# Reordering the output projection of cross attention by column halves, with the fifth expert buffer moved

## Chip, cores, metric

The kernel runs on one core of a Trainium2 chip. The metric is device time in microseconds of one execution; lower is better. A core has five instruction streams that run side by side and meet only at semaphores: TensorE (PE in the profile; its weight loads are PEld), VectorE (DVE), ScalarE (ACT), GpSimd (POOL) and SyncE (SP), which here does nothing but issue transfers. Sixteen DMA engines move the data.

## What is computed

One layer of a streaming encoder on x (512 tokens by 1024 channels, float32):

```python
h = rmsnorm(x, norm_mix_g);  x = x + parallel_mixers(h, ...)          # attention and DeltaNet
h = rmsnorm(x, norm_x_g);    m = rmsnorm(mem, norm_mem_g)
x = x + memory_cross_attention(h, m, w_cq, w_ck, w_cv, w_co)          # 4 heads of 128, 256 memory tokens
h = rmsnorm(x, norm_ffn_g);  x = x + hierarchical_moe(h, ...)         # 4 groups of 8 experts, 2 of them per token
return rmsnorm(x, norm_final_g)
```

In cross attention `o` is 512 by 512 and the last step is `o @ w_co`, with `w_co` 512 by 1024. In the mixture every one of the 32 experts has a gate and an up matrix (1024 by 256) and a down matrix (256 by 1024), 3 MiB in all, 96 MiB for the 32. Each is used for the tokens that chose it (64 slots per expert).

## The kernel before

Tokens lie in four tiles of 128. The work up to the experts is cut into jobs, each one group of matmuls into one of eight PSUM banks. `job_order` returns the list, and each engine walks through the same list and emits only its own part of each job; so the list fixes the order on every engine. TensorE raises one counter after each job (`job_done` waits for it), and `job_empty` waits until a job's bank has been emptied. The jobs near the change, t being the token tile:

- ("xp", t, hp): TensorE transposes the attention probabilities of two heads; ScalarE copies them out.
- ("xv", t): probabilities times values. ScalarE writes the rounded high part of the result to `h_hi`, VectorE the rest to `h_lo`.
- ("co", t, n): the output projection of tile t, columns 512n to 512n+511: twelve 128 by 512 matmuls (high by high, high by low, low by high for four blocks). VectorE adds the bank to the residual `xres`. After n = 1, ScalarE squares the whole row of `xres` and sums it, and GpSimd makes the inverse root of six small operations.
- ("hT", "ffn", t, q): four transposes of half of `xres` tile t; ScalarE copies them out (for the very last one, VectorE).
- ("rt", t): the router, 16 small matmuls. VectorE then picks the group and the two experts in some twelve small operations, of which the next to last (`oh[2]`) raises `oh_ready`; ScalarE writes the normed rows and a DMA stores them to `h_rows` in memory, from which the experts gather.
- ("pos", t): the rank of each token in its expert's list; it waits for `oh_ready` of tile t. VectorE makes the slot masks from it. Ahead of ("pos", 3) stand three filler matmuls.
- ("g0", t), ("ls",), ("most",): the first expert's rows gathered by matmuls, the lists of all experts, the largest count. ("g0", 0) comes directly after the last projection.

The end of the list before is, tile by tile: co(0,0), co(0,1), xp(3), xv2, hT 0, co(1,0), co(1,1), rt0, xv3, hT 1, co(2,0), co(2,1), rt1, pos0, hT 2, co(3,0), pos1, rt2, hT(3,0), co(3,1), g0 0, hT(3,1), pos2, rt3, g0 1, pos3, g0 2, ls, g0 3, most.

The split weights of a projection lie in `w_high` and `w_low`, two slots each; the two column halves of `w_co` are the last two chunks and take different slots.

After the jobs come the experts. Six buffers of 3 MiB (`UNROLL`) hold their weights, three transfers of 1 MiB each (`load_part(b, i)` with i = 0 gate, 1 up, 2 down). Buffers 0 to 4 lie in `arena`, whose upper half is the same memory as `h_hi`, `h_lo`, `w_high` and `w_low`; buffer 5 is the ring that held earlier weights. Before the change buffer 4 covers both slots of `w_high` and one of `w_low`. SP asks for the first six experts as soon as the memory is free, in its own fixed order; from the seventh on, it waits for the gate and up parts of two buffers earlier to have landed, and then for the product that read the buffer last:

```python
sp.wait_ge(w_loaded[(b - 2) % UNROLL], i * 32 + (32 if b >= 2 else 0))
sp.sem_inc(loading, 1)
sp.wait_ge(gu_done, i * UNROLL + (b + 1 - UNROLL))
```

An expert on TensorE: `gate_up` (line 1363, 64 small matmuls), the turning of the next expert's rows (line 1350), a transpose of the hidden rows (line 1385) and `down_rows` (line 1373, 8 matmuls).

Of the kernel before, what the change touches and what calls it, by code (L numbers as in the profile page):

```python
# [34 lines left out]
T = 512  # L35
NT = T // P
D = 1024
# [24 lines left out]
UNROLL = 6  # L62
EW = 2 * KD * FE + 2 * D
# [52 lines left out]
def pieces_after(job):  # L116

    k = job[0]
    if k in ("tA", "tk", "tAT", "tv"):
        return 1  # L120
    if k in ("P", "PX") and job[1] % 2:
        return 1 if job[2] < 5 else 2
    return 2 if k in ("u", "S") or job == ("w", 1) else 0


def job_order():

    jobs = [("vec",)] + [("hT", "mix", t, q) for t in range(NT) for q in range(2)]
    jobs += [("z", 0, 0), ("z", 0, 1), ("conv", 0)]
    for i in range(1, 12):  # L130
        if i == 4:
            jobs.append(("bias",))
        jobs.append(("conv", i))
        if i >= 3 and i - 3 < 8:
            jobs.append(("ss", i - 3))
    jobs += [("ab_k",), ("z", 1, 0), ("ab",), ("z", 1, 1), ("gcum",)]
    jobs += [("ak",), ("av",)] + [("aq", j) for j in range(4)]

    def chunk_pair(a, b):
        out = []  # L140
        for kind in ("G", "kk", "qk", "tA", "tk", "tAT", "tv"):
            out += [(kind, a), (kind, b)]
        for n in range(1, len(LEVELS)):
            out += [("P", a, n), ("P", b, n)]
            for c in (a, b):
                out.append(("PX", c, n))
        out += [("w", c) for c in (a, b) if c]
        for c in (a, b):
            out += [("u", c)] + [("o1", c)] * (c > 0) + [("S", c)] * (c < NT - 1) + [("o2", c)]
        return out  # L150

    delta = chunk_pair(0, 1) + chunk_pair(2, 3)
    pieces = [("gp", f, kk) if kk < KD - 1 else ("ga", f) for f in range(8) for kk in range(KD)]
    for job in delta:
        jobs.append(job)
        for _ in range(pieces_after(job)):
            jobs += pieces[:1]
            pieces = pieces[1:]
    jobs += pieces
    sc = [[("sc", t, 0), ("sc", t, 2), ("sc", t, 1), ("sc", t, 3)] for t in range(NT)]  # L160
    pt = [[("pt", t, g) for g in range(4 if t else 2)] for t in range(NT)]
    jobs += sc[0] + [("gb", 0)] + sc[1] + [("gb", 1), ("gb", 2)] + pt[0] + sc[2] + [("gb", 3), ("pv", 0)]
    jobs += pt[1] + sc[3] + [("gb", 4)] + [("ty", c) for c in range(NT)] + [("pv", 1)] + pt[2] + [("gb", 5), ("pv", 2), ("gb", 6)]
    jobs += pt[3] + [("gb", 7), ("pv", 3)]
    jobs += [("hT", "mem", t, q) for t in range(NM) for q in range(2)]
    jobs += [("cv", 0), ("cv", 1)]
    for half in range(2):
        jobs += [(k, f) for k in ("ub", "ua") for f in range(4 * half, 4 * half + 4)]
    jobs += [(k, n, t) for n in range(2) for k in ("wp", "wo") for t in range(NT)]
    turn = [[("hT", "x", t, q) for q in range(2)] for t in range(NT)]  # L170
    jobs += turn[0] + turn[1] + [("ck", 0)] + turn[2] + turn[3] + [("ck", 1)]

    for hp in range(2):
        jobs += [("cq", 2 * hp)] + [("xp", t, 0) for t in range(2)] * hp + [("cq", 2 * hp + 1)] + [("xs", t, hp) for t in range(NT)]
    jobs += [("xp", 0, 1), ("xp", 1, 1)]
    tail = [("xv", 0), ("xp", 2), ("xv", 1), ("co", 0), ("xp", 3), ("xv", 2), ("T", 0), ("co", 1), ("rt", 0),
            ("xv", 3), ("T", 1), ("co", 2), ("rt", 1), ("pos", 0), ("T", 2)]
    for stage, t in tail:
        if stage in ("xv", "rt", "pos"):
            jobs.append((stage, t))  # L180
        else:
            jobs += [("hT", "ffn", t, q) if stage == "T" else (stage, t, q) for q in range(2)]
    jobs += [("co", 3, 0), ("pos", 1), ("rt", 2), ("hT", "ffn", 3, 0), ("co", 3, 1), ("g0", 0), ("hT", "ffn", 3, 1), ("pos", 2), ("rt", 3)]
    jobs += [("g0", 1), ("pos", 3), ("g0", 2), ("ls",), ("g0", 3), ("most",)]
    return jobs

# [7 lines left out]


FILL = {("pos", NT - 1): 3, "turned": 2}
LAST_TURN = ("hT", "ffn", NT - 1, 1)


# [10 lines left out]
def emptied_by(job):  # L210

    if job[0] in PARTIAL:
        return None
    if job == LAST_TURN:
        return "dve"
# [33 lines left out]
def program(nc, x, mem, rel_bias_table, norm_mix_g, w_in, a_sink, b_conv_w, b_A_log, b_dt_bias, b_norm_g,  # L249
            w_up_a, w_up_b, w_out, norm_x_g, norm_mem_g, w_cq, w_ck, w_cv, w_co, norm_ffn_g,  # L250
            w_group_router, b_group_router, w_expert_router, b_expert_router,
            w_exp_gate, w_exp_up, w_exp_down, norm_final_g, consts, dest_ids, pad_list, out):
    jobs = job_order()
    at = {job: n for n, job in enumerate(jobs)}
    nth = {}
# [63 lines left out]
    with ExitStack() as ctx:  # L319
        def sb(name, shape, dt=F32):  # L320
            return ctx.enter_context(nc.sbuf_tensor(name, shape, dt))

        def sem(name):
            return ctx.enter_context(nc.semaphore(name))
# [6 lines left out]
        hT = sb("hT", [P, KD, T])  # L331
# [3 lines left out]
        ring = sb("ring", [P, RING, CHUNK_W])  # L335
# [4 lines left out]
        rt = sb("rt", [P, 1280])  # L340
        arena_words = 32768
# [63 lines left out]
        first_at = rows[:, 0, 0:NT * CAP].rearrange("p (t s) -> p t s", t=NT)  # L405
        x_turned = [r.rearrange("p (k t) -> p k t", k=KD) for r in x_row]
        probT = [rows[:, n, :].rearrange("p (h m t) -> p h m t", h=X_HEADS, m=NM) for n in range(2)]
        gain_out = arena[:, arena_words - D:arena_words]

        cut = cutter(hT[:, :, :].rearrange("p k t -> p (k t)"), KD * T)  # L410
        xg = cut(DEEP * D, "p (b d) -> p b d", b=DEEP)[0:CAP]
# [115 lines left out]
        turned, turned_sb = sem("turned"), sem("turned_sb")  # L527
# [38 lines left out]
        def job_done(eng, job):  # L566

            eng.wait_ge(done, at[job] + 1)

        def job_empty(eng, job):  # L570

            eng.wait_ge(emptied[emptied_by(job)], nth[job])
# [37 lines left out]
        def bank_of(job):  # L610
            return bank[:, bank_index[job], :]
# [11 lines left out]
        def zs_of(job):  # L623

            _, n, tp = job
            return zs[:, 2 * tp:2 * tp + 2, 2 * n:2 * n + 2, :].rearrange("p t h d -> p t (h d)")
# [77 lines left out]

        def expert_parts(b):

            w = arena[:, b * EW:(b + 1) * EW] if b < UNROLL - 1 else ring[:, :, :].rearrange("p r w -> p (r w)")
            return [w[:, 0:KD * FE].rearrange("p (k f) -> p k f", k=KD),
                    w[:, KD * FE:2 * KD * FE].rearrange("p (k f) -> p k f", k=KD),
                    w[:, 2 * KD * FE:EW].rearrange("p (k n) -> p k n", k=2)]  # L710

        def expert_sources(e):
            pick = bass.ds(e, 1) if not isinstance(e, int) else slice(e, e + 1)
            return [w_exp_gate[0, pick].rearrange("o (p k) f -> (o p) k f", k=KD),
                    w_exp_up[0, pick].rearrange("o (p k) f -> (o p) k f", k=KD),
                    w_exp_down[0, pick].rearrange("o (k p) n -> (o p) k n", p=P)]

        @block.sync
        def _(sp):
# [3 lines left out]
            def load_part(b, i):  # L723
                source = expert_sources(b)[i]
                if b == 0 and i < 2:
                    source = (w_exp_gate, w_exp_up)[i][0, 0].rearrange("(k p) f -> p k f", p=P)
                sp.dma_start(expert_parts(b)[i], source).then_inc(down_loaded[b] if i == 2 else w_loaded[b], 16)
# [47 lines left out]
            load_part(2, 0)  # L775
            job_done(sp, ("xv", NT - 1))
            load_part(2, 1)
            job_done(sp, ("co", NT - 1, 1))
            load_part(2, 2)
            load_part(3, 1)  # L780
            sp.wait_ge(last_hrow_out, 16)
            for i in range(3):
                load_part(4, i)

            def load_expert(i, b):
                parts, sources = expert_parts(b), expert_sources(i * UNROLL + b)
# [38 lines left out]
        @block.gpsimd  # L825
        def _(pool):
            after, _, _, _ = steps(pool, step["pool"])

            after(pool.memset(w_ab[:, :, 8:32], 0.0), ab_clear)
# [183 lines left out]
        def _(pe):  # L1013
# [314 lines left out]
            for n, job in enumerate(jobs):  # L1328
                if before_in_bank[job] and before_in_bank[job][0] not in PARTIAL:
                    job_empty(pe, before_in_bank[job])  # L1330
                if job[0] == "sc" and job[2] < 2:
                    continue
                for _ in range(FILL.get(job, 0)):
                    pe.matmul(bank_of(job)[:, 0:256], ident, cst[:, 0:256], start=True, stop=True)
# [3 lines left out]
            job_empty(pe, spare)  # L1338
            for _ in range(FILL["turned"]):
                pe.matmul(bank_of(spare)[:, 0:256], ident, cst[:, 0:256], start=True, stop=True)  # L1340
# [93 lines left out]
        def _(act):  # L1434
# [51 lines left out]
            for n, job in enumerate(jobs):  # L1486
# [133 lines left out]
                if k == "co" and c == 1:  # L1620
# [6 lines left out]
                    if t == NT - 1:  # L1627
                        act.wait_ge(ffn_rstd, NT)
                        copy(normed_row[t], xres[:, t, :], hrow_ready, scale=rstd[:, 10 + t:11 + t])
                        act.dma_start(h_rows[t * P:(t + 1) * P, :], normed_row[t]).then_inc(last_hrow_out, 16)  # L1630
                if job[:2] == ("hT", "ffn") and job != LAST_TURN:
                    _, _, t, q = job
# [52 lines left out]
        def _(dve):  # L1685
# [50 lines left out]
            for job in jobs:  # L1736
# [27 lines left out]
                if k == "bias":  # L1764
                    after(nc.vector.tensor_copy(bias_f[0:A_HEADS, :], o[0:A_HEADS, 0:BIAS_W]), biasf_ready)
                    tell(e)
                if job == LAST_TURN:
                    after(nc.vector.tensor_copy(x_turned[NT - 1][:, 4:KD, :], oh4), e)
# [335 lines left out]
```

## Time and profile before

| | before |
|---|---|
| time, median of 3 runs | 867.97 us (867.77 to 870.35) |
| the profiled execution | 867.52 us, of which 865.7 us is the span |
| TensorE busy | 792.1 us, 91% of the span |
| VectorE, ScalarE, GpSimd busy | 351.9, 241.5, 292.8 us |
| moved by DMA | 162.77 MB, mean 188 GB/s |
| mean granted TensorE clock | 0.982 of full speed |

The span is the time between the first and the last instruction of the trace; 1.8 us of the execution lie around it. All times in the rows below count from the start of the span. A busy TensorE is not one at its peak, since matmuls overlap, so in the rows the distance from one start to the next tells the cost, not the duration.

### The profile page before, as it was taken

What the parts mean: (1) busy time and instruction counts of PE and PEld (TensorE: products, weight loads), DVE (VectorE), ACT (ScalarE), POOL (GpSimd) and SP (SyncE); (2) the same over time, 40 slices, a digit from 0 to 9 for tenths busy, and PEclk for the clock granted to TensorE, in tenths of its full rate; (3) what the DMA queues carried; (4) which work ended last, traced back from release to release, by engine and by line L of the source; (5) the groups of instructions that cost most, each with busy time, mean ns of one, the idle gap of its engine ahead of it and who ended that gap; (6) DMA issues with size and microseconds to landing.
All of it is one profiled execution on the core that took longest, in us unless ns stands there. A gap on an engine that the chain in (4) does not pass through costs nothing.

```text
span 865.7 us, 14886 instructions
## 1 busy us (share of the span) xinstructions
PE 792.1 (91%) x5813; PEld 643.7 (74%) x5813; DVE 351.9 (41%) x756; ACT 241.5 (28%) x418; POOL 292.8 (34%) x263
## 2 busy tenths in 40 slices
PE   5999999899899989999998998998999999987783
PEld 5888798788788866778886876887777777765541
DVE  6388760563573672236613512363222222212115
ACT  5333242111321657522222545330111111110102
POOL 3723444432332234032443245252333333332110
PEclk9999999999999998999999899989999999999998
DMA  9845504202201250356477282648999999999946
GB/s 251 161 97 108 113 10 98 49 1 50 50 19 33 49 145 1 70 117 187 91 155 207 50 243 97 268 170 323 387 384 385 390 389 390 385 391 389 397 171 249
DMA packets 73230, 162.77 MB, mean 188 GB/s; under 512 B 18834, under 2 KB 46306, under 8 KB 65240
## 3 DMA queue, kind: packets, MB, share of 16 engines
q1 hardware_dynamic: 65712, 150.66, 54.8%
q0 software_dynamic: 5472, 9.82, 3.4%
q10 hardware_dynamic: 1992, 1.55, 0.9%
q8 instruction: 36, 0.59, 0.3%
q14 instruction: 18, 0.15, 0.1%
HBM read 157.31 MB, written 13.04 MB: 197 GB/s over the span
## 4 chain that ended last, share of the span: by engine, by line
PE 56%; DMA 24%; DVE 8%; issue 5%; ACT 4%; POOL 2%; SPq 1%; ACTq 0%; DVEq 0%; POOLq 0%
PE bank L1019 14%; DMA arena<-in_w_exp_up 14%; PE bank L1026 11%; PE bank L1028 11%; PE bank L1027 11%; DMA ring<-in_w_exp_up 8%; PE bank L1363 3%; PE bank L1373 1%; PE bank L1320 1%; DVE arena L1755 1%; DMA ring<-in_w_cq 1%; PE bank L1229 1%; DMA arena<-y_half 1%; ACT w_high L1438 1%; DVE hT L1772 1%
## 5 line engine op out<-in xcount | busy, mean ns | idle before, releaser
L1026 PE MATMUL bank<-h_hi,w_high 128*128 128x512 f32 x296 | 123.9, 419 | 2.3 <-DVEq L561 2.0
L839 POOL TENSOR_TENSOR ring_low<-ring,w_high 128x2048 fp32r<-128x2048 f32 (+1 forms) x16 | 71.4, 4459 | 149.9 <-ACT w_high L1438 133.2
L1027 PE MATMUL bank<-h_lo,w_high 128*128 128x512 f32 x296 | 116.9, 395 | 0.0
L1363 PEld LDWEIGHTS bank<-arena,hT 128*64 128x64 f32 x1728 | 96.6, 136 | 26.4 <-issue 23.5
L1363 PE MATMUL bank<-arena,hT 128*64 128x128 f32 x1728 | 100.7, 274 | 9.4 <-DMA arena<-in_w_exp_up 8.5
L839 POOL TENSOR_TENSOR w_low<-ring,w_high 128x2048 fp32r<-128x2048 f32 x14 | 64.5, 4610 | 74.6 <-ACT w_high L1438 62.5
L2025 DVE SCALAR_TENSOR_TENSOR rt<-rt,bank 128x128 f32<-128x128 f32 x32 | 9.2, 288 | 175.4 <-ACT rt L1650 173.7
L1438 ACT ACTIVATE w_high<-ring 128x2048 fp32r<-128x2048 f32 (+1 forms) x32 | 58.8, 1838 | 62.8 <-PE bank L1028 31.2
L1026 PEld LDWEIGHTS bank<-h_hi,w_high 128*128 128x128 f32 x296 | 56.6, 191 | 15.2 <-DVEq L561 2.3
L1028 PE MATMUL bank<-h_hi,ring_low 128*128 128x512 f32 x168 | 67.1, 399 | 0.0
L1027 PEld LDWEIGHTS bank<-h_lo,w_high 128*128 128x128 f32 x296 | 56.6, 191 | 9.7
L1373 PE MATMUL bank<-arena,rt 128*64 128x512 f32 x216 | 52.3, 605 | 10.4 <-DVE rt L2029 10.4
L950 POOL DMA_INDIRECT y_half<-rows,cst x32 | 32.7, 1021 | 79.3 <-ACT rows L1654 78.4
L1026 PE MATMUL bank<-w_high,h_hi 128*128 128x512 f32 (+1 forms) x144 | 51.8, 360 | 0.5 <-ACT w_high L1438 0.5
L1028 PE MATMUL bank<-w_high,h_lo 128*128 128x512 f32 (+1 forms) x144 | 51.0, 354 | 0.0
L1028 PE MATMUL bank<-h_hi,w_low 128*128 128x512 f32 x128 | 50.0, 390 | 0.0
L1654 ACT ACTIVATE rows<-bank 128x512 f32<-128x512 f32 x32 | 19.1, 598 | 109.3 <-PE bank L1373 109.3
L1027 PE MATMUL bank<-w_low,h_hi 128*128 128x512 f32 (+1 forms) x128 | 44.8, 350 | 0.0
L1650 ACT ACTIVATE rt<-bank 128x128 f32<-128x128 f32 x32 | 8.9, 278 | 107.9 <-PE bank L1363 107.9
L945 POOL DMA_INDIRECT hT<-h_rows,rt x31 | 30.4, 981 | 24.6 <-POOL rt L940 24.6
L1028 PEld LDWEIGHTS bank<-h_hi,ring_low 128*128 128x128 f32 x168 | 32.2, 192 | 7.7
L1438 ACT ACTIVATE arena<-bank 128x512 f32<-128x512 f32 (+1 forms) x39 | 23.3, 597 | 47.5 <-PE bank L1028 32.2
(312 smaller groups left out, 1412.7 us busy)
## 6 DMA issues: line engine op xcount, KB each, us to landing
arena<-in_w_exp_gate SPq DMA_DIRECT2D x27, 1024.0 KB
arena<-in_w_exp_up SPq DMA_DIRECT2D x27, 1024.0 KB
arena<-in_w_exp_down SPq DMA_DIRECT2D x27, 1024.0 KB
ring<-in_w_in SPq DMA_DIRECT2D x33, 512.0 KB, 6.4
ring<-in_w_exp_gate SPq DMA_DIRECT2D x5, 1024.0 KB
ring<-in_w_exp_up SPq DMA_DIRECT2D x5, 1024.0 KB
ring<-in_w_exp_down SPq DMA_DIRECT2D x5, 1024.0 KB
xres<-in_x SPq DMA_DIRECT2D x8, 512.0 KB, 7.2
```

The costliest lines, as they stand in the source:

```text
L839: after(pool.tensor_tensor(low, full, high, ALU.subtract), w_lo)
L945: pool.indirect_dma_start(out=xg[:, b % DEEP, :], out_offset=None, in_=h_rows, in_offset=bass.IndirectOffsetOnAxis(ap=idx[b][0:CAP, :], ax ...
L950: pool.indirect_dma_start(out=y_half, out_offset=bass.IndirectOffsetOnAxis(ap=at_y, axis=0), in_=ysb[:, y, :], in_offset=None, bounds_chec ...
L1019: ins = pe.matmul(o, l, r, start=(n == 0), stop=(n == len(pairs) - 1))
L1026: pe.matmul(o, l_hi, r_hi, start=(n == 0), stop=False)
L1027: pe.matmul(o, l_hi, r_lo, start=False, stop=False)
L1028: ins = pe.matmul(o, l_lo, r_hi, start=False, stop=(n == count - 1))
L1363: ins = pe.matmul(bank[CAP * half:CAP * half + CAP, 1, P * n:P * n + P], xgT[:, x, kk, :], w[:, kk, P * half:P * half + P], start=(kk == 0 ...
L1373: ins = pe.matmul(bank[CAP * half:CAP * half + CAP, o, :], hidT[:, CAP * kk:CAP * kk + CAP], down[:, kk, 512 * half:512 * half + 512], sta ...
L1438: after(nc.scalar.activation(o, i, ACT.Copy, scale=scale), s)
L1654: nc.scalar.activation(ysb[:, y, :], bank[:, 4 + b % 2, :], ACT.Copy).then_inc(y_sb, 1)
L2025: nc.vector.scalar_tensor_tensor(out=gated, in0=gate_th, scalar=1.0, in1=bank[:, 1, 0:P], op0=ALU.add, op1=ALU.mult).then_inc(step["dve"], 1)
```

## The change

No operation is added or removed. Three things move.

The order of the jobs: the first column halves of tiles 0, 1 and 2 are done as soon as their inputs are there, with xv3 among them; then co(0,1) and co(3,0); then hT 0, co(1,1), rt0, hT 1, co(2,1), rt1, pos0, hT 2, hT(3,0), pos1, rt2, co(3,1). From co(3,1) on the list is the old one.

The place of buffer 4: from the end of buffer 3 to the end of the arena, 2048 words further up. It now covers one slot of `w_high` (that of the first column half) and both slots of `w_low`. The row of final gains goes into the gap before it.

The asking: parts 0 and 2 of buffer 4 lie where the weights of the first column half were, and SP asks for them once co(3,0) is done, ahead of parts (2,2) and (3,1). Part 1 of buffer 4 is asked for where all three were, behind the landing of the last rows in `h_rows`.

```diff
-    tail = [("xv", 0), ("xp", 2), ("xv", 1), ("co", 0), ("xp", 3), ("xv", 2), ("T", 0), ("co", 1), ("rt", 0),
-            ("xv", 3), ("T", 1), ("co", 2), ("rt", 1), ("pos", 0), ("T", 2)]
...
-    jobs += [("co", 3, 0), ("pos", 1), ("rt", 2), ("hT", "ffn", 3, 0), ("co", 3, 1), ("g0", 0), ("hT", "ffn", 3, 1), ("pos", 2), ("rt", 3)]
+    turned = [[("hT", "ffn", t, q) for q in range(2)] for t in range(NT)]
+    jobs += [("xv", 0), ("xp", 2, 0), ("xp", 2, 1), ("xv", 1), ("co", 0, 0), ("xp", 3, 0), ("xp", 3, 1), ("xv", 2), ("co", 1, 0), ("xv", 3), ("co", 2, 0)]
+    jobs += [("co", 0, 1), ("co", 3, 0)] + turned[0] + [("co", 1, 1), ("rt", 0)] + turned[1] + [("co", 2, 1), ("rt", 1), ("pos", 0)] + turned[2]
+    jobs += [("hT", "ffn", 3, 0), ("pos", 1), ("rt", 2), ("co", 3, 1), ("g0", 0), ("hT", "ffn", 3, 1), ("pos", 2), ("rt", 3)]
...
+CO_PARTS = (0, 2)
...
-        gain_out = arena[:, arena_words - D:arena_words]
+        gain_out = arena[:, 4 * EW:4 * EW + D]
...
-            w = arena[:, b * EW:(b + 1) * EW] if b < UNROLL - 1 else ring[:, :, :].rearrange("p r w -> p (r w)")
+            at_word = b * EW if b < UNROLL - 2 else arena_words - EW
+            w = arena[:, at_word:at_word + EW] if b < UNROLL - 1 else ring[:, :, :].rearrange("p r w -> p (r w)")
...
             job_done(sp, ("xv", NT - 1))
             load_part(2, 1)
+            job_done(sp, ("co", NT - 1, 0))
+            for i in CO_PARTS:
+                load_part(4, i)
             job_done(sp, ("co", NT - 1, 1))
             load_part(2, 2)
             load_part(3, 1)
             sp.wait_ge(last_hrow_out, 16)
             for i in range(3):
-                load_part(4, i)
+                if i not in CO_PARTS:
+                    load_part(4, i)
```

## Rows read from the trace of the kernel before

**Rows 1.** The page, the span in 40 slices of 21.6 us.

```profile
GB/s 251 161 97 108 113 10 98 49 1 50 50 19 33 49 145 1 70 117 187 91 155 207 50 243 97 268 170 323 387 384 385 390 389 390 385 391 389 397 171 249
```

**Rows 2.** Chain that ended last: start us, length us, what.

```profile
633.80 16.43 DMA ring<-in_w_exp_up
...
828.90 3.78 PE bank L1363 x64
```

**Rows 3.** Waits of SP's queue: us in total, times, longest.

```profile
SPq L792 <- PE bank L1363: 16.3, 6, 5.0
```

**Rows 4.** Timeline of SP's queue: start us, us, line, transfer.

```profile
585.54 0.33 SPq L727 DMA_DIRECT2D arena<-in_w_exp_gate  x1
...
595.10 0.36 SPq L792 DMA_DIRECT2D arena<-in_w_exp_gate  x1
...
604.57 0.34 SPq L792 DMA_DIRECT2D arena<-in_w_exp_gate  x1
...
611.77 0.33 SPq L792 DMA_DIRECT2D arena<-in_w_exp_gate  x1
```

**Rows 5.** Stretches of 1 us: busy PE, PEld, DVE, ACT, POOL, PEclk, DMA share, GB/s.

```profile
586.00:587.00 1.00, 1.00 (x10) 0.98 (x9) 0.89 (x4) 0.00 (x0) 0.00 (x0) 1.00 0.88 131
...
594.00:595.00 1.00, 0.94 (x18) 0.69 (x13) 0.00 (x0) 0.00 (x0) 0.51 (x1) 1.00 1.02 410
595.00:596.00 1.00, 0.00 (x0) 0.00 (x0) 0.53 (x2) 0.28 (x1) 0.45 (x1) 1.00 0.82 160
```

**Rows 6.** Timeline of TensorE and VectorE between router tile 1 and projection (3,1).

```profile
564.03 1.07 PE L1066 MATMUL bank<-cst,xres 128*128 128x128 f32 x8
564.11 0.22 DVE L1965 SCALAR_TENSOR_TENSOR rt<-bank,tiny,rt 128x4 f32<-128x4 f32 x1 [1.05 <-PE bank L1019]
...
564.86 0.48 PE L1026 MATMUL bank<-w_high,h_hi 128*128 128x512 f32 x1
...
566.93 0.25 DVE L1980 SCALAR_TENSOR_TENSOR rt<-cst,rt 128x32 f32<-128x32 f32 x1
...
567.71 0.53 PE L1019 MATMUL bank<-rt,cst 128*128 128x32 f32 x4
...
568.08 1.95 PE L1019 MATMUL bank<-rt,hT 128*128 128x36 f32 x16
...
568.66 0.69 DVE L1958 TENSOR_TENSOR xres<-xres,bank 128x512 f32<-128x512 f32 x1
...
569.86 0.63 PE L1066 MATMUL bank<-cst,xres 128*128 128x128 f32 x4
...
570.60 0.22 DVE L1965 SCALAR_TENSOR_TENSOR rt<-bank,tiny,rt 128x4 f32<-128x4 f32 x1
...
574.12 0.69 DVE L1958 TENSOR_TENSOR xres<-xres,bank 128x512 f32<-128x512 f32 x1
```

**Rows 7.** Timeline of TensorE's weight load at the start of projection (0,1).

```profile
540.33 0.19 PEld L1026 LDWEIGHTS bank<-w_high,h_hi 128*128 128x128 f32 x1 [0.35 <-issue]
```

**Rows 8.** Stretches of 1 us, columns as in rows 5: the clock after router tile 3.

```profile
578.00:579.00 1.00, 1.00 (x9) 1.00 (x9) 0.34 (x2) 0.49 (x1) 0.79 (x3) 0.71 1.15 311
...
585.00:586.00 1.00, 1.00 (x10) 1.00 (x9) 0.48 (x5) 0.00 (x0) 0.00 (x0) 0.87 0.00 0
```

**Rows 9.** Timeline between router tile 3 and position tile 3.

```profile
576.53 1.95 PE L1019 MATMUL bank<-rt,hT 128*128 128x36 f32 x16 [0.58 <-DVE hT L1768]
...
578.31 3.56 PE L1320 MATMUL bank<-rows,hT 128*128 128x64 f32 x16
...
581.45 0.25 DVE L1980 SCALAR_TENSOR_TENSOR rt<-cst,rt 128x32 f32<-128x32 f32 x1
...
581.66 2.87 PE L1334 MATMUL bank<-cst 128*128 128x256 f32 x6
...
584.32 0.90 PE L1019 MATMUL bank<-rt,cst 128*128 128x32 f32 x4
```

**Rows 10.** Timeline of TensorE where the clock fell at 476 us.

```profile
476.40 1.94 PE L1077 MATMUL bank<-cst,rows 128*128 128x128 f32 x8 [3.79 <-ACT rows L1462]
```

More of the change, by code:

```diff
@@ L175, in job_order @@
     jobs += [("xp", 0, 1), ("xp", 1, 1)]
-    tail = [("xv", 0), ("xp", 2), ("xv", 1), ("co", 0), ("xp", 3), ("xv", 2), ("T", 0), ("co", 1), ("rt", 0),
-            ("xv", 3), ("T", 1), ("co", 2), ("rt", 1), ("pos", 0), ("T", 2)]
[L178 to L182, printed above, removed]
-    jobs += [("co", 3, 0), ("pos", 1), ("rt", 2), ("hT", "ffn", 3, 0), ("co", 3, 1), ("g0", 0), ("hT", "ffn", 3, 1), ("pos", 2), ("rt", 3)]
+    turned = [[("hT", "ffn", t, q) for q in range(2)] for t in range(NT)]
+    jobs += [("xv", 0), ("xp", 2, 0), ("xp", 2, 1), ("xv", 1), ("co", 0, 0), ("xp", 3, 0), ("xp", 3, 1), ("xv", 2), ("co", 1, 0), ("xv", 3), ("co", 2, 0)]
+    jobs += [("co", 0, 1), ("co", 3, 0)] + turned[0] + [("co", 1, 1), ("rt", 0)] + turned[1] + [("co", 2, 1), ("rt", 1), ("pos", 0)] + turned[2]
+    jobs += [("hT", "ffn", 3, 0), ("pos", 1), ("rt", 2), ("co", 3, 1), ("g0", 0), ("hT", "ffn", 3, 1), ("pos", 2), ("rt", 3)]
     jobs += [("g0", 1), ("pos", 3), ("g0", 2), ("ls",), ("g0", 3), ("most",)]
```

## The prediction

> **What bounds the kernel now.** I began with the page's slices [rows 1]: from about 606 us on the DMA engines move 384 to 397 GB/s in every slice until the last two, while before that they are half idle. The chain of waits says the same [rows 2]: after the fifth expert it is made of transfers, one behind the other, from 633.80 to 828.90 us, and only the last expert's products and the final norm follow. So the end of the kernel is the end of a stream of weights, and the question is where that stream starts. All that matters of a change ahead of it is what it does to that start.
>
> SP's own queue shows the start [rows 3, 4]. The last part of the first six experts is asked for at 585.54 to 586.4 us, behind the store of the last rows. The seventh expert, the first that reuses a buffer, is asked for at 595.10, the eighth at 604.57. Line 792 waited six times, and each time for line 1363, the gate and up product of the expert that held the buffer. It is TensorE that lets the stream go, not the landing of buffer 4. The 1 us stretches confirm it [rows 5]: 410 GB/s until 595 and 160 in the stretch after it. Summed from 586 to 595, nine stretches moved 3.3 MB, which is the 3.1 MB of buffer 4 and little else. The transfers of buffer 4 end at about 594.9, as the first gate and up product does; then the engines idle or move small rows until the seventh expert's weights arrive. At 604.57 it is the same once more, and from there the stream is full: an expert takes TensorE 7.2 us (604.57 to 611.77 [rows 4]) and the DMA engines more than 8 (16.43 us for two [rows 2]).
>
> So the time is that of the second gate and up product's end plus a fixed stream. I call that moment the release.
>
> **The DMA part of the change.** Two parts of 1 MiB are asked for some 30 us earlier, at the end of co(3,0), where the engines are idle for long stretches. They move at 410 GB/s [rows 5], so 2.1 MB leave 5.1 us of the queue between 585 and 595. What is behind them is part (4,1), alone now, and then nothing until TensorE releases a buffer. Buffer 4 would be full by about 590 instead of 595, and is not read before the fifth expert, whose product ends three times 7.2 us after 604.57. The gain is 5.1 us of idle DMA, not of time; on the path it is 0. Its cover is the first two gate and up products; were they 5 us faster, the early parts would pay. The wait of SP for co(3,0) has behind it only (2,2) and (3,1), which wait for co(3,1) anyway; (2,1), one place ahead of it, is asked for earlier too, since xv3 comes earlier. POOL's and ACT's queues keep their transfers; they gain an emptier DMA at 590 to 597, where the gathers go, but the turning of the second expert's rows follows the first down product, not the gather. 0 again.
>
> **The order of the jobs.** TensorE's work is the same: nothing is added. What changes is what stands between a router job and the rank that waits for its result. Before, VectorE starts on router tile 1 at 564.11 and `oh[2]` is written at 566.93 to 567.18; TensorE meanwhile does pos0, hT 2 (0.83 us from start to start) and co(3,0), 564.86 to 567.71, 2.85 us, and pos1 starts without a gap [rows 6]. Now co(3,0) has gone ahead, and only pos0, hT 2 and hT(3,0) (half of hT 2, 0.4 us) are left to cover the 3.15 us from 564.03 to 567.18: TensorE will stand idle for 3.15 - 0.83 - 0.4, about 1.9 us, ahead of pos1. That is the fill that was taken away.
>
> How late is the end of the section? The thread that decides is VectorE's. From 564.11 to 574.12, where it adds co(3,1), it has no idle time: router tile 1, pos0, the add of co(3,0), pos1, router tile 2 (570.60) [rows 6]. That is 10.01 us, of which the add of co(3,0), now earlier, is 0.7; 9.3 are left. It starts later by the projection that now stands ahead of it, 2.85, less the wait at the start of co(0,1) for its low weights, which goes since that job comes 10 us later: at most 0.35 [rows 7], by matmul starts 0.1. So the add of co(3,1), and all that follows, comes 2.85 - 0.1 - 0.7, about 2.0 us later. TensorE is in time for it: pos1 at 569.9, the router of tile 2 (1.78 from 568.08 to 569.86) done by 572.3, VectorE ready for it at 572.6; co(3,1) done by 574.9, its add at 576.1. The chains of copies on ACT (hT 2 copied by 569.6, wanted at 570.3) and the masks on POOL have slack. Bounds: 1.6 if that wait counts whole, 2.9 if VectorE's chain is also held up by a late router of tile 2.
>
> **The clock.** In the rows of this kernel TensorE's granted clock drops from 2.4 to 1.2 GHz at 578.4 and comes back at 585.3, worked out from the 0.71 and the 0.87 of the two mixed stretches [rows 8], after hT(3,1), pos2, 0.58 us idle and the small matmuls of router tile 3 [rows 9]. It costs on the path [rows 9]: g0 1 takes 3.35 us instead of half of it, the fillers 2.66 instead of 1.33, so pos3 starts at 584.32 where the result it needs was there at 581.70: 2.5 us. The fall at 476 came after idle time alone, 3.79 us [rows 10]. In the new order router tile 1, pos0, hT 2, hT(3,0), 1.9 us idle, pos1 and router tile 2 stand in a row with no projection between them, 7.5 us with more idle time than the stretch that brought the clock down at 578.4. I expect it to fall there, in the gap or behind it. A low stretch of the same 6.8 us over busy TensorE costs half, 3.4 us; some of it may fall in the gap, so I take 3.0. If the clock then stays up behind router tile 3, the 2.5 us come back. Bounds of the clock's part: -2.5 (no fall at all) and +3.4 (two falls, or one that hides in no gap).
>
> **Sum.** 2.0 (order) + 3.0 (early fall) - 2.5 (late fall gone) + 0 (transfers) = +2.5 us on the release, and one for one on the end. On the profiled execution's own time, 867.52, that is 870.0. The median shown is 0.45 above that execution, so 870.0 to 870.5; I take 870.2.
>
> **Rivals.**
> - *The clock falls early and late:* 2.0 + 3.0 = +5.0, 872.5. For it: the stretch after router tile 3 is as sparse as before. Against: its place against the first fall moves.
> - *The clock falls late only, as before:* +2.0, 869.5. For it: 1.9 us idle is half of the 3.79 us of the fall at 476 [rows 10].
> - *No fall:* 2.0 - 2.5, 867.0.
> - *The parts asked for early do pay (other sign):* if the seventh expert's transfer in truth queues behind buffer 4, whose last bytes land at the moment of release, the stream starts 5.1 us earlier. With the order's +2.0 and the clock unchanged that is 864.4; it decides only if SP's wait at 595.10 ended with the landing and not with line 1363, and TensorE's second product, at 604.4, did not hold the eighth. The waits and the stretches speak against it [rows 3, 5]: at 595 the engines had room and nothing to move.
>   The Trainium skill ("DMA: Bandwidth & Descriptors", Anatomy of one DMA) splits a transfer into a fixed part of about 2 us and bytes at 436 GB/s. By it the two parts would be worth 4.8 us and this rival would end at 864.7; the trace's 410 GB/s is a little slower.
> - *The change does nothing that shows:* the fill turns out elsewhere, ±0.5: 868.
>
> **Chances.** Early fall only 0.42; late only 0.15; both 0.15; none 0.07; early parts pay 0.11; nothing 0.10. About 0.3% of the time, 2.6 us, is what a measurement of this kernel can tell from no change: below 865.4 is faster, above 870.6 slower. The likeliest case lies near the upper edge; I put 0.17 of its 0.42 above it. Slower: 0.17 + 0.15 + some of the rest, 0.35. Faster: 0.11 + 0.03, 0.14. The rest, 0.51, within. The range from 866.0 to 873.3 leaves out the early parts' case and the tails; the likeliest case alone has 869.0 to 871.3.
>
> **What would show it.** In the profile after: SP asks for (4,0) and (4,2) at about 556 and for the seventh expert 2 to 5 us after 595.10; the DMA engines stand idle for several us just before that request; TensorE shows idle time of 1.5 to 2 us before pos1 (the router's 128x32 product), waiting for VectorE; the add of co(3,1) comes 2 us later or, after a fall, up to 2.5; the low stretch of the clock begins before g0 0. From the release to the end the distance is unchanged, 828.90 - 604.57 = 224.3 us to the last product. I am wrong if that distance shrinks, if there is no gap before pos1, or if the release comes earlier than 604.

## The result, and the profile after

| | before | after |
|---|---|---|
| time, median | 867.97 us (15 runs, 866.89 to 875.40) | 872.13 us (15 runs, 869.58 to 879.87) |
| ratio | | 1.0041, 95% interval 1.0022 to 1.0061 |
| the profiled execution | 867.52 us, span 865.7 | 870.39 us, span 868.6 |
| TensorE busy, mean granted clock | 792.1 us, 0.982 | 793.3 us, 0.979 |

The change made the kernel 0.41% slower, 3.6 us. All ratios here are formed from fast executions; the two medians lie a little further apart, 4.2 us. The forecast time of 870.2 is 1.3 us (0.15%) under what the ratio makes of the old median, 871.5, and the measured time is inside the range. The measured loss is more than the 2.6 us that I had called the bound of "no change"; its interval runs from 1.9 to 5.3 us.

First the timeline of SP's queue in the changed kernel: start, length, line, transfer. An x2 is two requests merged into one row.

```profile
548.89 0.33 SPq L725 DMA_DIRECT2D arena<-in_w_exp_up  x1
557.07 0.33 SPq L725 DMA_DIRECT2D arena<-in_w_exp_gate  x1
557.44 22.44 SPq L725 DMA_DIRECT2D arena<-in_w_exp_down  x2
579.92 11.59 SPq L725 DMA_DIRECT2D arena<-in_w_exp_up  x2
598.25 0.36 SPq L794 DMA_DIRECT2D arena<-in_w_exp_gate  x1
...
607.72 0.34 SPq L794 DMA_DIRECT2D arena<-in_w_exp_gate  x1
```

Parts (4,0) and (4,2) are asked for at 557.1 and 557.4, as the change says. The merged rows hide that (2,2) comes at 579.5 behind co(3,1), then (3,1), and at 591.2 part (4,1). The seventh expert is asked for at 598.25 and the eighth at 607.72, against 595.10 and 604.57 [rows 4]: 3.15 us later. Not all of that is the change's. Its first job, xv0, starts at 534.22 us in this execution and at 532.96 in that of before; up to there both kernels are the same, and from one execution to the next this start moves (532.8 to 535.9 in the fourteen profiles below). The start of xv0 in TensorE's timeline, before and after:

```profile
532.96 2.02 PE L1019 MATMUL bank<-rows,arena 128*128 128x128 f32 x16 [0.94 <-ACT rows L1438]
...
534.22 2.02 PE L1021 MATMUL bank<-rows,arena 128*128 128x128 f32 x16 [0.94 <-ACT rows L1440]
```

So I count from the start of xv0: 62.14 and 71.61 us to the two requests before, 64.03 and 73.50 after, +1.89 on each.

The changed kernel's busy times in stretches of 1 us (PE, PEld, DVE, ACT and POOL, then the granted clock); the last two numbers are the DMA engines' share and GB/s:

```profile
589.00:590.00 1.00, 1.00 (x12) 1.00 (x11) 0.79 (x3) 0.00 (x0) 0.36 (x1) 1.00 0.37 148
590.00:591.00 1.00, 1.00 (x31) 0.93 (x31) 0.28 (x1) 0.00 (x0) 0.00 (x0) 1.00 0.04 16
591.00:592.00 1.00, 1.00 (x19) 0.96 (x15) 0.49 (x3) 0.00 (x0) 0.00 (x0) 1.00 0.00 0
592.00:593.00 1.00, 1.00 (x12) 1.00 (x10) 0.12 (x1) 0.00 (x0) 0.36 (x2) 1.00 0.80 131
```

The bytes that were taken out of this place left it idle. Now TensorE's timeline of the changed kernel where the order changed, which answers to [rows 6] and [rows 9]:

```profile
567.78 1.50 PE L1068 MATMUL bank<-cst,xres 128*128 128x128 f32 x12
571.06 0.60 PE L1021 MATMUL bank<-rt,cst 128*128 128x32 f32 x4 [1.78 <-ACT hT L1440]
571.50 2.73 PE L1021 MATMUL bank<-rt,hT 128*128 128x36 f32 x16
...
579.30 1.90 PE L1322 MATMUL bank<-rows,hT 128*128 128x64 f32 x16
...
582.59 1.95 PE L1021 MATMUL bank<-rt,hT 128*128 128x36 f32 x16 [0.58 <-DVE hT L1770]
584.37 1.98 PE L1322 MATMUL bank<-rows,hT 128*128 128x64 f32 x16
586.18 1.51 PE L1336 MATMUL bank<-cst 128*128 128x256 f32 x6
587.82 0.63 PE L1021 MATMUL bank<-rt,cst 128*128 128x32 f32 x4
```

VectorE's timeline of the same kernel:

```profile
570.71 0.25 DVE L1982 SCALAR_TENSOR_TENSOR rt<-cst,rt 128x32 f32<-128x32 f32 x1
...
574.38 0.22 DVE L1967 SCALAR_TENSOR_TENSOR rt<-bank,tiny,rt 128x4 f32<-128x4 f32 x1 [0.76 <-PE bank L1021]
...
579.58 0.69 DVE L1960 TENSOR_TENSOR xres<-xres,bank 128x512 f32<-128x512 f32 x1 [1.70 <-PE bank L1030]
```

And two of its stretches, to be read for the clock (the number behind POOL):

```profile
572.00:573.00 1.00, 1.00 (x10) 1.00 (x8) 0.75 (x6) 0.00 (x0) 0.59 (x3) 0.74 0.00 0
...
579.00:580.00 1.00, 1.00 (x9) 0.90 (x8) 0.42 (x1) 0.00 (x0) 0.70 (x2) 0.85 0.00 0
```

TensorE stands idle for 1.78 us ahead of pos1. The profile names a copy of ScalarE as the releaser, but it is `oh[2]` of VectorE, line 1982, that ends at 570.96, 0.1 us before pos1 starts. At 572.5 the clock falls (the 0.74 of its stretch) and comes back at 579.3: all but the first us of router tile 2 and all of co(3,1) run at 1.2 GHz. VectorE, which led this section before without a gap, now waits twice for TensorE, 0.76 and 1.70 us. g0 0 starts 45.08 us after xv0 instead of 40.12. Then the late fall is missing: g0 1 and the fillers take 1.81 and 1.64 us from start to start, not 3.35 and 2.66, and pos3 starts 53.60 after xv0 against 51.36.

### The profile page after: what moved, and what is told of

Same layout as the page of the kernel before. It is cut to its first block, busy times and chain, and to the rows that moved or that the text cites. A ratio compares the mean times of both kernels' runs of the same rounds, so it can differ in the third digit from the quotient of the medians.

```text
span 868.6 us, 14886 instructions
## 1 busy us (share of the span) xinstructions
PE 793.3 (91%) x5813; PEld 644.5 (74%) x5813; DVE 354.5 (41%) x756; ACT 241.4 (28%) x418; POOL 292.8 (34%) x263
## 4 chain that ended last, share of the span: by engine, by line
PE 56%; DMA 24%; DVE 9%; issue 5%; ACT 4%; POOL 2%; SPq 1%; DVEq 0%; POOLq 0%; ACTq 0%
PE bank L1021 14%; DMA arena<-in_w_exp_up 14%; PE bank L1028 11%; PE bank L1030 11%; PE bank L1029 11%; DMA ring<-in_w_exp_up 8%; PE bank L1365 2%; PE bank L1375 1%; DVE arena L1757 1%; DMA ring<-in_w_cq 1%; PE bank L1231 1%; ACT w_high L1440 1%; PE bank L1177 1%; PE bank L1322 1%; DMA arena<-y_half 1%
```

## The experiments

Each has its own comparison with the kernel before on the same chip. Beside the ratio stands what its profile says: the start of g0 0, of pos3, and SP's requests for the seventh and eighth expert, all in us after the start of xv0.

| kernel | ratio, 95% interval | g0 0 | pos3 | 7th | 8th |
|---|---|---|---|---|---|
| before | | 40.12 | 51.36 | 62.14 | 71.61 |
| after | 1.0041 (1.0022 to 1.0061) | 45.08 | 53.60 | 64.03 | 73.50 |
| e1, parts alone | 0.9986 (0.9971 to 1.0002) | 40.10 | 51.37 | 62.13 | 71.60 |
| e2, order alone | 1.0053 (1.0035 to 1.0070) | 45.02 | 54.60 | 65.28 | 74.75 |
| e3, after with the gap filled | 1.0023 (0.9993 to 1.0053) | 41.88 | 51.97 | 62.30 | 71.77 |
| e4, after with co(3,0) back | 1.0013 (0.9999 to 1.0028) | 40.58 | 52.29 | 62.62 | 72.09 |
| e5, before with one filler | 1.0005 (0.9981 to 1.0029) | 40.14 | 48.83 | 61.46 | 70.79 |
| e12, the same again | 1.0007 (0.9992 to 1.0022) | 40.09 | 48.77 | 61.19 | 70.82 |
| e6, after with both filled | 0.9989 (0.9970 to 1.0007) | 41.89 | 51.98 | 62.31 | 71.78 |
| e7, buffer 4 asked late | 1.0057 (1.0036 to 1.0079) | 40.09 | 51.46 | 67.76 | 74.43 |
| e8, late, two parts early | 0.9988 (0.9967 to 1.0010) | 40.09 | 51.46 | 63.05 | 71.60 |
| e9, e1 with one filler | 0.9975 (0.9956 to 0.9993) | 40.09 | 48.77 | 59.21 | 68.68 |
| e10, e1 with two fillers | 0.9956 (0.9932 to 0.9980) | 40.13 | 48.96 | 59.39 | 68.86 |
| e11, e9 and the first expert | 0.9968 (0.9940 to 0.9996) | 40.09 | 48.78 | 59.21 | 68.68 |

**Which half of the change costs.** e1 is the kernel before with the hunks of `gain_out`, `expert_parts` and `load_part` alone; e2 has only the new `jobs` lines.

> The order of the jobs as before; only buffer 4 moved to the arena's end and parts (4,0) and (4,2) asked for behind co(3,0). My theory: the release (SP's request for the eighth expert) is TensorE's, so the request stays where it was against the start of xv0 (71.6 us after it) and the time is that of before within 0.5 us, with 5 us of idle DMA just before the seventh expert's request. Rival A (the early parts pay): 3 to 5 us faster, about 864. Rival B (the early transfers or the new place cost something, and they are what made the changed kernel slower): 2 to 4 us slower, 870 to 872.

> The new order of the jobs with the old place of buffer 4 and all its parts asked for at the end. My theory: the whole loss of the change, ratio 1.003 to 1.006 to the kernel before, with a gap of 1.8 us ahead of pos1 and the clock falling in or behind it. The landing of buffer 4 comes later than before by the 4 us that the store of the last rows comes later, near the release, so up to 0.5 us more than the changed kernel is possible. Rival A (early parts pay in the changed kernel and hide a larger loss of the order): 3 to 5 us slower than the changed kernel, 874 to 876. Rival B: same as before, 868.

e1: the requests come at 62.13 and 71.60, to 0.01 us those of before. In e1 the early parts gain nothing at the release, though the two are asked for some 18 us earlier than in the kernel before. e2, in its six executions, has the whole loss. The transfers neither made the change slow nor hid a larger loss. In e2's profile the clock fell twice, early and late. Its stretches:

```profile
571.00:572.00 1.00, 1.00 (x7) 1.00 (x6) 0.78 (x6) 0.00 (x0) 0.69 (x2) 0.51 0.00 0
...
585.00:586.00 1.00, 1.00 (x3) 0.82 (x3) 0.87 (x5) 0.00 (x0) 0.00 (x0) 0.50 1.15 475
```

That is the rival with two falls. It cost 3.14 us at the release here, 1.25 more than in the profile after.

**Gap or order.** e3 puts fillers into the gap, e4 puts the projection back into it.

```diff
 # e3
-FILL = {("pos", NT - 1): 3, "turned": 2}
+FILL = {("pos", 1): 3, ("pos", NT - 1): 3, "turned": 2}
 # e4, in the list of jobs after
-... ("co", 0, 1), ("co", 3, 0)] + turned[0] + ... + turned[2]
-... [("hT", "ffn", 3, 0), ("pos", 1), ("rt", 2), ("co", 3, 1), ...
+... ("co", 0, 1)] + turned[0] + ... + turned[2]
+... [("co", 3, 0), ("pos", 1), ("rt", 2), ("hT", "ffn", 3, 0), ("co", 3, 1), ...
```

> The changed kernel with three filler matmuls of 128x256 (about 1.5 us at full clock) in the gap ahead of pos1; their result is thrown away. My theory: they fit into the 1.8 us for which TensorE waits anyway, so the gap costs nothing more, and the clock no longer falls before co(3,1) (saves 3.0 us there); but then it may fall behind router tile 3 as in the kernel before (costs 2.5 us). So the section's VectorE chain ends 2.0 us later than before instead of 4 to 4.5, and the time is 867.5 with no fall at all to 870 with the late fall. Rival C (the clock falls because of the small router matmuls, not of the gap): the fall stays near 572 us and the time stays at that of the changed kernel, 871 to 872.

> The changed kernel with one job moved: co(3,0) stands again between hT 2 and pos1, hT(3,0) again behind router tile 2. The parts of buffer 4 are still asked for behind co(3,0), so some 12 us later than in the changed kernel. My theory: the gap ahead of pos1 is gone, the chain of VectorE is that of before, and the clock falls where it fell before: the time of before within 0.7 us, 867.5 to 868.7. Rival D (the loss comes from elsewhere in the new order, such as copies on ScalarE that come later, or from the place of the buffer): it stays at 871 to 872.

TensorE's timeline of e3:

```profile
569.90 1.46 PE L1336 MATMUL bank<-cst 128*128 128x256 f32 x6
571.78 0.63 PE L1021 MATMUL bank<-rt,cst 128*128 128x32 f32 x4 [0.43 <-DVE rt L1982]
572.25 1.95 PE L1021 MATMUL bank<-rt,hT 128*128 128x36 f32 x16
...
576.89 1.89 PE L1322 MATMUL bank<-rows,hT 128*128 128x64 f32 x16
```

The early fall is gone, so rival C fell, and the gap still costs: pos1 waits for line 1982, here named as the releaser. g0 0 starts at 41.88. So the order alone is worth 41.88 - 40.12 = 1.76 us up to there, and the clock 45.08 - 41.88 = 3.20. The late fall was back from 583.5 on, but only 3.4 us long where it is 6.8 in the kernel before, and that gives 1.60 back: from g0 0 to the seventh request are 20.42 us against 22.02. At the release e3 is therefore only 0.16 us late. e4 takes the 1.76 away but for 0.46; those have a place of their own, since hT(0,1) now comes directly behind co(0,1) and waits for its add, as TensorE's timeline of e4 shows:

```profile
556.49 0.63 PE L1068 MATMUL bank<-cst,xres 128*128 128x128 f32 x4 [0.50 <-DVE xres L1960]
```

In the changed kernel co(3,0) stands in that place. So one projection of 2.8 us cannot cover both waits.

**The late fall.** e5 (and e12) is the kernel before, e6 the changed kernel, with a filler in the 0.58 us ahead of router tile 3.

```diff
 # e5, e12                                              # e6 also has ("pos", 1): 3
+FILL = {("rt", NT - 1): 1, ("pos", NT - 1): 3, "turned": 2}
```

> The kernel before with one filler matmul of 128x256 (0.5 us) ahead of router tile 3, in the 0.58 us that TensorE waits there; its result is thrown away. My theory (the clock falls there since idle time and small matmuls come together): the fall at 578 goes, the result of router tile 3 is waited for at once, the eighth expert is asked for 69.1 us after the start of xv0 instead of 71.6, and the time is 2 to 2.5 us lower (ratio 0.997 to 0.9975). Rival: the small matmuls alone bring the fall, so it stays, and with it the 71.6 us; same time.

> The changed kernel with the three fillers ahead of pos1 and the one ahead of router tile 3. My theory: no fall between xv0 and the release; the order's 1.8 us are left and the late fall's 2.5 are saved, so the eighth expert is asked for 70.9 us after xv0, and the time is that of the kernel before less 0.5 us, ratio 0.998 to 1.000, with fewer slow executions than the changed kernel. Rival (the loss of the changed kernel is the clock's and not the order's): below 0.997.

In e5 the fall is gone and pos3 starts 2.53 us earlier, and yet the time is that of before. The timeline of e5, in which ScalarE's activation stands for the end of the first gate and up product:

```profile
592.21 0.28 ACT L1650 ACTIVATE rt<-bank 128x128 f32<-128x128 f32 x1 [3.31 <-PE bank L1363]
...
594.46 0.36 SPq L792 DMA_DIRECT2D arena<-in_w_exp_gate  x1
...
596.26 1.07 PE L1350 MATMUL bank<-cst,hT 64*128 64x64 f32 x8 [0.35 <-DMA hT<-h_rows,rt]
```

The product is done at 592.2, SP asks 2.3 us later, when the gate and up parts of buffer 4 have landed (its wait for `w_loaded` two buffers back; the next experiment shows why they land so late). The second expert's rows come 0.35 us late too. The product's end came 2.9 us earlier (59.2 us after xv0 against 62.1), and most of that was turned into a wait for transfers. Then, in those sparse us, the clock fell once more, and the second product took 5.40 us instead of 3.74.

e6's interval (0.9970 to 1.0007) lies wholly below that of after (1.0022 to 1.0061). But the late fall came in spite of the filler, and the eighth request comes at 71.78, as in e3, and not at the forecast 70.9. Of e6's twelve stretches from 572 on TensorE is 0.98 and 0.94 busy in those of 578 and 579 and 1.00 in all others; the last three are:

```profile
581.00:582.00 1.00, 1.00 (x12) 1.00 (x11) 0.24 (x2) 0.39 (x1) 0.77 (x3) 1.00 1.05 344
582.00:583.00 1.00, 1.00 (x10) 1.00 (x10) 0.79 (x5) 0.76 (x1) 0.82 (x3) 0.85 0.95 229
583.00:584.00 1.00, 1.00 (x6) 1.00 (x6) 0.86 (x6) 0.00 (x0) 0.02 (x1) 0.50 0.86 328
```

So my account of that fall (idle time and small matmuls together) holds only in part: with 0.08 us of idle time in twelve it still came. Small matmuls are not the whole of it either, since the same ones with the same filler kept the clock up in the profiles of e5, e12 and e9. What tells these cases apart was not tried.

**How much slack the transfers had.** e7 is the kernel before, e8 is e1, both with one more wait for the last request.

```diff
             sp.wait_ge(last_hrow_out, 16)
+            job_done(sp, ("g0", NT - 1))
```

> The kernel before, with one more wait: SP asks for all three parts of buffer 4 only when g0 3 is done, 4.4 us later than before (about 57.1 us after xv0). The last bytes of buffer 4 land then at about 66.5 after xv0, behind the end of the first gate and up product. My theory: the slack of the transfers before the release, some 3 us, is used up; the stream starts about 1.5 us late: time +1 to +2 us. If the transfers had no slack (rival A, that the early parts pay in the kernel before): +4.4 us. If they had more than 4.4 us: 0.

> The same late wait, with buffer 4 at the arena's end and parts (4,0) and (4,2) asked for early, so only part (4,1) is late. My theory: 1 MiB lands at about 61 us after xv0, ahead of the release, and nothing is lost: the time of before within 0.5 us, and 1 to 2 us less than with all three parts late. That would be the one case in which the early parts pay. Rival: it loses as much as the kernel with all three late, since SP's wait and not the bytes is what costs.

I was wrong on e7: asking 4.6 us later cost 5.0 us (0.57%). SP's wait for the gate and up parts is line 789 (790 in e7). Its row in before, e5 and e7, in this order; the time ahead of "to" is the first pass, the one for buffer 4:

```profile
L789 SPq EVENT_SEMAPHORE  x26: 17/17/17, 592.9 to 812.8; - x26
L789 SPq EVENT_SEMAPHORE  x26: 17/17/17, 594.2 to 813.0; - x26
L790 SPq EVENT_SEMAPHORE  x26: 17/17/17, 602.5 to 819.8; - x26
```

In the kernel before the two parts are there at 592.9 and SP asks at 595.10. In e5 and e7, where the landing decides, it asks 0.3 us behind it. So the landing had about 1.9 us of slack, less than the 3 I had said but not nothing. What I had missed is that the landing itself takes longer: 7.36 us from the request (585.54) in before, 8.5 in e5 (585.67) and 10.22 in e7 (592.28). For e7 that makes 4.6 later, 2.9 longer, less 1.9 of slack: 5.6 us, which is what the seventh request lost (67.76 against 62.14). The DMA queues between request and landing, in before (one row), e5 and e7 (two rows each), with packets, MB and share; q1 carries the weights, q0 the gathers that POOL issues:

```profile
q1 hardware_dynamic: 366, 2.42, 85.8%
...
q1 hardware_dynamic: 371, 2.44, 80.5%
q0 software_dynamic: 72, 0.16, 7.1%
...
q1 hardware_dynamic: 420, 2.64, 75.8%
q0 software_dynamic: 177, 0.37, 12.7%
```

In before no byte of a gather moves until gate and up have landed. In e5 TensorE's lead brings the gathers forward, in e7 the transfers are pushed back, and in both the two meet. The stretches of e7 (the last three numbers are the granted clock, the DMA engines' share and GB/s) show the rate:

```profile
597.00:598.00 1.00, 1.00 1.01 414
598.00:599.00 1.00, 1.00 1.02 262
...
600.00:601.00 1.00, 1.00 1.02 270
601.00:602.00 1.00, 1.00 1.04 295
```

The DMA engines are as busy as ever (share 0.95 to 1.07) but move 262 to 315 GB/s for seven us, 598 to 605. I had reckoned with 410. POOL issued three gathers of rows between 592.5 and 597.5 us, and their bytes fall into the same us; that they are the cause of the low rate was not tried by itself.

The eighth request of e7 is only 2.8 us late, and yet the time is 5.0: what counts is how much of the weights is left. On q1, from 80 us after xv0 to the end, that is 83.08 MB in before, 84.64 in e7, 83.09 in e5 and 81.99 in e9 below. The 1.56 MB more of e7 are 4.0 us at the 390 GB/s of the full stream [rows 1]. e5 has asked earlier and moved no more. With two parts out of the way (e8) the same late wait costs nothing, 5.8 us less than e7 by the medians. That is the worth of the early parts; the 1.9 us of slack hide it in the kernel before.

**Both together.** e9, e10 and e11 are e1 with fillers, so with the order of before.

```diff
 # e9                                                    # e10: ("rt", NT - 1): 2
+FILL = {("rt", NT - 1): 1, ("pos", NT - 1): 3, "turned": 2}
 # e11 is e9 and, in expert(), for the first expert only
+                for _ in range(2 if turn_last else 0):
+                    pe.matmul(bank[:, 7, 0:256], ident, cst[:, 0:256], start=True, stop=True)
                 pe.wait_ge(hid_ready, e1)
...
                 if turn_last:
                     turn_next()
+                    pe.matmul(bank[:, 7, 0:256], ident, cst[:, 0:256], start=True, stop=True)
```

> The order before, one filler ahead of router tile 3 (as in the kernel before with one filler) and buffer 4 moved with parts (4,0) and (4,2) asked for early. My theory, revised: without the late fall TensorE is 2.9 us earlier and then the landing of buffer 4 holds the release (SP asked for the seventh expert 2.3 us behind the end of the first product). With two parts out of the way that hold is gone: the seventh expert is asked for at 59.3 us after xv0 instead of 61.5, the eighth at 68.7 if the clock doesn't fall in the first experts and at 70 to 70.4 if it does; time 1.5 to 3 us under the kernel before, ratio 0.9965 to 0.998. Rival (early parts are worth nothing in any case): the eighth at 70.8 as without them, same time as before.

> The same with two fillers ahead of router tile 3. The second no longer fits into the 0.58 us wait: it delays router tile 3 by 0.45 us. If one filler doesn't always keep the clock up, this one does it more often and has fewer slow executions: ratio 0.9965 to 0.998. If one is enough, it is 0.4 us slower than with one.

> The kernel with early parts and one filler, and also three fillers in the gaps of the first expert (two while VectorE and ScalarE make the hidden rows, one while the second expert's rows are copied), into a free bank. My theory: in some executions the clock falls in those gaps (it fell at 66.1 us after xv0 in the kernel before with one filler, and made the second gate and up product 5.4 us long instead of 3.8); the fillers prevent it, so the eighth expert is asked for at 68.7 to 69.0 in each profile; ratio 0.996 to 0.9975, the best of all. Rival: the fillers delay the first expert by more than they save; ratio as with one filler or above.

> The kernel before with one filler ahead of router tile 3, a second time, on the chip of the three kernels with early parts: the comparison for them. Expected as the first time: ratio 0.998 to 1.002, the seventh expert asked for some 2 us behind the end of the first gate and up product.

In e9's timeline SP asks for the seventh expert 0.05 us behind the start of ScalarE's activation, where e5 took 2.3:

```profile
595.01 0.28 ACT L1656 ACTIVATE rt<-bank 128x128 f32<-128x128 f32 x1 [3.31 <-PE bank L1369]
595.06 0.36 SPq L798 DMA_DIRECT2D arena<-in_w_exp_gate  x1
...
604.53 0.34 SPq L798 DMA_DIRECT2D arena<-in_w_exp_gate  x1
```

59.21 and 68.68 us after xv0 were forecast as 59.3 and 68.7. For neither part alone is a gain shown (the interval of e1 reaches 1.0002, that of e12 starts at 0.9992), for both together it is: 0.9975, 0.9956 and 0.9968, all three with intervals below 1. By the times alone e9 and e1 overlap; it is the profiles that tell them apart, 68.68 against 71.60 at the eighth request. e10 has the lowest ratio and e11 the lowest median (865.20 us, e10 865.95, the kernel before on their chip 868.84); the intervals of the three overlap, so which number of fillers is best stays open. The second filler of e10 made pos3 0.19 us later and not 0.45. e11's fillers were to prevent a fall in the first expert, but e9's profile has none there either, so their worth is not shown.

## Why the prediction was right, and where it was off

*What bounds the kernel.* For this change it is right that the time is the release plus a fixed stream: from the eighth expert's request to the end of the span are 261.2 us before and 260.9 after. As a rule it is too simple: over the fourteen profiles this distance is 260.2 to 263.1, most in e7, where the seventh expert's transfers came late. Right too that SP's request was TensorE's to release in the kernel before (parts landed at 592.9, request at 595.10). The profile's difference of 2.8 us in the span is 1.26 before xv0, which no edit touches, +1.89 at the release, -0.3 behind it.

*The DMA part, 0.* Right for this change, and e1 shows it apart from the rest. Wrong was what I said of its cover, "were they 5 us faster, the early parts would pay". The cover was 1.9 us and not 5, and it shrinks as TensorE gets faster, since the gathers then come forward into the transfers: e5, whose first product ended 2.9 us earlier, was held for 2.3. The end of all three transfers at 594.9, which I had read, says nothing of it, as SP waits only for gate and up.

*The order, +2.0.* It measured +1.76 (e3). The gap, forecast as 1.9, was 1.78; it lay where it was said to. As the fall made TensorE late, it was no longer VectorE's chain that led, which I had not said. The add of co(3,1) I had put at up to 2.5 us later after a fall; it came 4.2 later (45.36 us after xv0 against 41.16). My own terms, 2.0 and 3.0, should have told me so.

*The clock, +3.0 and -2.5.* The early fall came, at 572.5, and cost 3.20. The missing late fall gave back, from g0 0 to the seventh request, 22.02 - 18.95 = 3.07: 2.72 up to pos3 and 0.35 behind it, where I had stopped counting though the low stretch ran on to 585.3. Sum 1.76 + 3.20 - 3.07 = +1.89, where I had +2.5.

*The size of the whole.* This is the step that missed most. I took one case, the early fall alone, as likeliest at 870.2, and the profiled execution, 870.39, is that case; but it is the fourth fastest of 15, and over all of them the loss is 3.6 us and not the 1.9 to 2.5 of that case. So the number of the profile was met, and that the median stayed in the range owes something to its width. e2's profile shows the other one, both falls, which I had given 0.15: +3.14 at the release. A mixture of the two could give the measured loss, and the changed kernel's times spread over 10 us; but only one execution of it was traced, so how often which fall comes was not shown, and why the loss is 3.6 us stays open to that extent. That it goes with the two gaps is shown by e6, the changed kernel with both places filled: 0.9989. For the early fall the profiles of e3 and e6 show the clock kept up; the late one came in both.

*The rival of the other sign* (early parts pay, 864.4) fell for this kernel (e1). That the landing of buffer 4 can hold the stream is true of a faster one (e9 against e12). The Trainium skill ("DMA: Bandwidth & Descriptors", Anatomy of one DMA) prices the moved bytes of a DMA that GpSimd issues at 436 GB/s. The 414 to 442 GB/s of e7's best stretches come near to that, its 262 to 315 do not.

## What to carry to other kernels

Before a job is moved ahead, look at what it was covering where it stood: here one 2.8 us projection hid a wait of VectorE's router chain and kept the clock up. When an engine is made faster, ask which transfers it brings forward and what these then meet: here TensorE's lead of 2.9 us could gain no more than the 1.9 us of slack, and the gathers that it brought forward among the weights took 1.1 of these; only with both changes was it all gained. Read the slack of a wait at the instruction that waits, for the very parts it waits for, and not at the last byte of the queue. A price that hangs on the granted clock has several answers, so forecast a mixture and not its likeliest case.

## What the runs showed of the hardware

The granted clock fell from 2.4 to 1.2 GHz at 582.7 us in e6, with TensorE at least 0.94 busy in each stretch of 1 us from 572 on, among small matmuls. The low stretches were 6.8 us long in some profiles (572.5 to 579.3 in after) and 3.4 in others (e3, e6). What the DMA engines moved fell from 414 to 262 GB/s from one us to the next at an unchanged busy share (e7), while gathers of rows were under way. The same two parts of 1 MiB took 7.4, 8.5 and 10.2 us from request to landing (before, e5, e7), with 0, 0.16 and 0.37 MB of gathers moved meanwhile.
